# Expert weights of a mixture-of-experts step: each gate-up transfer fills half of the columns of two ring units, each down transfer fills two units

## The chip, the core and the metric

The kernel is one program on one core of a Trainium2 chip. The metric is the device time of one execution in microseconds (us). The engines that matter here are PE (TensorE, the matmuls; PEld is its weight load), SP (SyncE, which issues the large loads), POOL (GpSimd, which issues the indirect row transfers), and the core's 16 DMA engines, which work for all the queues.

## The reference

One inference step of a transformer layer, in float32, for 256 prompt tokens and 8 x 16 sample tokens (384 rows of 1024). After the attention come the experts, which are what the change touches:

```python
def moe_ffn(h, w_router, b_router, w_gate_up, b_gate_up, w_down, b_down):
    ...
    top_val, top_idx = lax.top_k(logits, TOP_K)          # 4 of 32 experts for each row
    gate = jax.nn.softmax(top_val, axis=-1)
    ...
    def expert_block(args):
        tok, e = args
        gu = h[tok] @ w_gate_up[e] + b_gate_up[e]        # 1024 x 2048 weights
        return clamped_swiglu(gu) @ w_down[e] + b_down[e]    # 1024 x 1024 weights
```

Each of the 32 experts has 8 MB of gate-up weights and 4 MB of down weights (1 MB is 1024 KB here), and all of them are used in one step: 384 MB in all.

## The kernel before, in words

**Order of the work.** First come modulation, the input projection, attention and the router (about 370 us of the span), whose weights pass through a ring of six units of 1 MB (`ring`, 128 partitions x 8 KB). Then the expert part runs over blocks i, one expert each, filled with the rows that a table assigns to it; in the run shown there are 32 blocks. The blocks 0 to 3 are wide (96 rows, `WIDE = 4`), those from 4 on are small (64 rows).

**Weights and ring.** An expert is 12 units of 1 MB: gate-up units 0 to 7 and down units 0 to 3. Twelve slots of SBUF hold exactly one expert: gate-up units 0 to 5 in `ring_r` (six slots), gate-up units 6 and 7 in slots 4 and 5 of `ring`, the down units in slots 0 to 3 of `ring` (`gu_slot`, `dn_slot`). A gate-up slot kt holds, for each partition, row kt * 128 + p of the gate-up matrix: 2048 floats, in two parts `f` of 1024. In HBM (`moe_w`, 12 units for an expert, each 128 partitions x 8 KB) a gate-up unit holds one part f for two successive slots: unit 4 f + m has the part f of slots 2 m and 2 m + 1, 4 KB and 4 KB side by side in each partition. The load of one slot (`load_gu(i, expert, j)`) therefore takes 4 KB from unit j // 2 and 4 KB from unit 4 + j // 2, which stand 4 MB apart, for each partition. A down unit is 8 KB per partition on both sides (`load_dn`).

**Who waits for whom.** SP issues all these loads in one order: for each block the eight gate-up units of the next expert (`refill_gu`), then the four down units of this one (`refill_dn`). Ahead of each it waits until PE has used what is in the slot (`gu_unit_used`, `dn_unit_used`). On PE, `expert_block(i)` runs `gate_up(i)`, the turning of the next block's rows (`turn_x(i + 1)`), the down product of the block before (`down_wide` or `down_small(i - 1)`), and the turning of its own activations (`turn_act(i)`). Ahead of each unit's matmuls PE waits for that unit's load (`gu_sem[kt]`, `dn_sem[kt // 2]`), and its last matmul on the unit signals that it is used. ACT and DVE do the activation between, and scale the result rows. POOL gathers the rows of each block (`x_slots` from `h_rows`) and adds the results into `y_sum` by an indirect transfer.

**At the two ends.** Expert 0 is loaded ahead, during the attention, and expert 1 follows as PE uses expert 0. When the last down product is through, its rows are added to `y_sum`, read back (`y_got`) and finished by DVE and ACT.

Of the kernel before, what the change touches and what calls it, by code (L numbers as in the profile page):

```python
# [26 lines left out]
D = 1024  # L27
# [36 lines left out]
R_SLOTS = 6  # L64
# [93 lines left out]
def build(nc, ins, outs):  # L158
# [10 lines left out]
    def sem(name):  # L169
        return stack.enter_context(nc.semaphore(name))  # L170
# [160 lines left out]
            "x2_ready fin_ss fin_root fin_ready fin_stored pool_gate").split():  # L331
        S[name] = sem(name)
    slot_sem = [sem(f"slot_full{s}") for s in range(SLOTS)]
    gu_sem = [sem(f"gu_full{j}") for j in range(GU_UNITS)]
    dn_sem = [sem(f"dn_full{j}") for j in range(DN_UNITS)]
    got_sem = [sem(f"got_rows{n}") for n in range(NT)]
    cache_sem = [sem(f"cache_full{s}") for s in range(2)]
    window_sem = [sem(f"window_full{s}") for s in range(2)]
# [41 lines left out]
    def used_up(eng, key):  # L380

        if key[0] == "ada":
            eng.wait_ge(S["mod_unit_used"], key[1] + 1)
        else:
            filled(eng, "u" if key[0] == "in" else "o", key[1], NT - 1)
# [4 lines left out]
    def gu_slot(j):  # L390

        return ring_r[:, j, :] if j < R_SLOTS else ring[:, BASE_GU[j - R_SLOTS], :]

    def dn_slot(j):

        return ring[:, j, :]

    def gu_used(i, j):

        return i * GU_UNITS + (j + 1)  # L400
# [60 lines left out]
    @block.sync  # L461
    def _(sp):
        nc.sync.dma_start(cT[:, :, :], c_t).then_inc(S["loaded_c"], 16)
        def load_gu(i, expert, j):

            halves = moe_w[bass.ds(expert, 1), 0:GU_UNITS].rearrange("e (f k) p n -> k (e p) f n", f=2)
            src = halves[j // 2, :, :, (j % 2) * D:(j % 2 + 1) * D]
            nc.sync.dma_start(gu_slot(j).rearrange("p (f n) -> p f n", f=2), src).then_inc(gu_sem[j], 16)  # L468

        def load_dn(i, expert, j):  # L470

            src = moe_w[bass.ds(expert, 1), GU_UNITS + j].rearrange("e p n -> (e p) n")
            nc.sync.dma_start(dn_slot(j), src).then_inc(dn_sem[j], 16)  # L473

        def load_cache(b):

            k, slot = b % 2, b % 4
            if b >= 2:
                sp.wait_ge(S["pv_done"], item_no[("mla_s", b - 2, 0)] + 1)
            for dst, src in ((latT[:, k, :, 0:PAST], cache_lat_t[b]), (krT[NOPE:QK, k, 0:PAST], cache_kr_t[b]),  # L480
                             (lat[:, k], cache_lat[b]), (new_lat[:, k], o_lats[0, b])):
                nc.sync.dma_start(dst, src).then_inc(cache_sem[k], 16)
            if b >= 4:
                sp.wait_ge(S["pv_done"], item_no[("swa_s", b // 2 - 2, 0)] + 1)
            for dst, src in ((ck_sT[:, slot, 0:WINDOW], cache_k_t[b]), (cv_s[:, slot], cache_v[b]),
                             (new_v[:, slot], o_vs[0, b, WINDOW - Q_DEC:WINDOW].rearrange("t k d -> t (k d)"))):
                nc.sync.dma_start(dst, src).then_inc(window_sem[b // 2 % 2], 16)

        for n, key in enumerate(units):
            if key == ("out", 0):  # L490
                sp.wait_ge(S["out_stored"], 16 * N_EARLY_OUT)
                sp.wait_ge(S["lat_stored"], 16 * (1 + NB_DEC))
                sp.wait_ge(S["v_swa_ready"], 1)
                filled(sp, "ksT")
                filled(sp, "qT", NT - 1, 1)
                load_cache(0)
                load_cache(1)
            if n >= SLOTS:
                used_up(sp, units[n - SLOTS])
            if key[0] == "ada":  # L500
                group, kt = key[1] // KT, key[1] % KT
                src = ada_w[4 * group:4 * group + 4, kt // 4, :, (kt % 4) * 512:(kt % 4 + 1) * 512].rearrange("n p c -> p n c")
                dst = ring[:, n % SLOTS, :].rearrange("p (n c) -> p n c", n=4)
            elif key[0] == "in":
                src, dst = in_w[key[1]], ring[:, n % SLOTS, 0:KT * IN_COLS]
            else:
                src, dst = out_w[key[1]], ring[:, n % SLOTS, :]
            nc.sync.dma_start(dst, src).then_inc(slot_sem[n % SLOTS], 16)  # L508

        for n in range(2):  # L510
            used_up(sp, units[N_PRE - SLOTS + n])
            load_gu(0, 0, R_SLOTS + n)
        for b in range(2, NB_DEC):
            load_cache(b)
        filled(sp, "oS")
        for j in range(R_SLOTS):
            load_gu(0, 0, j)
        for j in range(DN_UNITS):
            used_up(sp, units[N_PRE - DN_UNITS + j])
            load_dn(0, 0, j)  # L520

        def refill_gu(i, expert):

            for j in range(GU_UNITS):
                sp.wait_ge(S["gu_unit_used"], gu_used(i - 1, j))
                load_gu(i, expert, j)

        def refill_dn(i, expert):

            for j in range(DN_UNITS):  # L530
                sp.wait_ge(S["dn_unit_used"], dn_used(i - 1, j))
                load_dn(i, expert, j)

        sp.wait_ge(S["table_ready"], 1)
        n_ovf = sp.value_load(order[0:1, NBLK:NBLK + 1], min_val=0, max_val=NOVF)

        def expert_of(i):
            return sp.value_load(order[0:1, bass.ds(i, 1)], min_val=0, max_val=NE - 1)  # L538

        refill_gu(1, expert_of(1))  # L540
        with sp.Fori(1, n_ovf + NE - 1) as i:
            refill_gu(i + 1, expert_of(i + 1))
            refill_dn(i, expert_of(i))
        refill_dn(n_ovf + (NE - 1), expert_of(n_ovf + (NE - 1)))
        sp.wait_ge(S["y_stored"], (n_ovf + NE) * 16 + 16)
        for t in range(NT):
            nc.sync.dma_start(y_got[:, t, :], y_sum[t * P:(t + 1) * P, :]).then_inc(got_sem[t], 16)
# [832 lines left out]
    def _(pe):  # L1380
# [345 lines left out]
        def gate_up(i, wide):  # L1726

            pe.wait_ge(S["sel_gu_ready"], i + 1)
            if wide:
                for r in range(NG):  # L1730
                    for j in range(4):
                        ins = nc.tensor.matmul(ps[strip(j), r, :], sel_gu[:, 0:G], piece(gu_bias, r if j < NG else NG),
                                               start=True, stop=False)
            else:
                for r in range(2):
                    for j in range(HALVES):
                        ins = nc.tensor.matmul(ps[half_array(j), r, :], sel_gu[:, :], piece(gu_bias, 2 * j + r),
                                               start=True, stop=False)
            ins.then_inc(S["gu_bias_done"], 1)
            pe.wait_ge(S["xT_ready"], i + 1)  # L1740
            for kt in range(GU_UNITS):
                pe.wait_ge(gu_sem[kt], i * 16 + 16)
                w = gu_slot(kt).rearrange("p (f s n) -> p f s n", f=2, s=2)
                if wide:
                    for r in range(NG):
                        for j in range(4):
                            group, c = (j, r) if j < NG else (r, NG)
                            ins = nc.tensor.matmul(ps[strip(j), r, :], xT[:, kt, strip(group)], piece(w[:, c // 2], c % 2),  # L1748
                                                   start=False, stop=(kt == GU_UNITS - 1))
                else:  # L1750
                    for r in range(2):
                        for j in range(HALVES):
                            ins = nc.tensor.matmul(ps[half_array(j), r, :], xT[:, kt, 0:SMALL], piece(w[:, j], r),  # L1753
                                                   start=False, stop=(kt == GU_UNITS - 1))
                ins.then_inc(S["gu_unit_used"], 1)

        def down_wide(i):
# [13 lines left out]
            ins.then_inc(S["dn_bias_done"], 1)  # L1771
            pe.wait_ge(S["aT_ready"], i + 1)
            for kt in range(KT):
                if kt % 2 == 0:
                    pe.wait_ge(dn_sem[kt // 2], i * 16 + 16)
                w = dn_slot(kt // 2)[:, (kt % 2) * D:(kt % 2 + 1) * D]

                def part(j, half, g):
# [20 lines left out]
        def down_small(i):  # L1799
# [8 lines left out]
            ins.then_inc(S["dn_bias_done"], 1)  # L1808
            pe.wait_ge(S["aT_ready"], i + 1)
            for kt in range(KT):  # L1810
                if kt % 2 == 0:
                    pe.wait_ge(dn_sem[kt // 2], i * 16 + 16)
                w = dn_slot(kt // 2)[:, (kt % 2) * D:(kt % 2 + 1) * D]
                for j in range(HALVES):
                    ins = nc.tensor.matmul(y_bank[0][half_array(j), :], aT[:, kt % 4, half_array(kt // 4)],  # L1815
                                           w[:, j * 512:(j + 1) * 512], start=False, stop=(kt == KT - 1))
                if kt % 2:
                    ins.then_inc(S["dn_unit_used"], 1)
# [101 lines left out]
```

## Time and profile before

| | us |
|---|---|
| median of 3 runs | 1448.55 (1445.28 to 1450.72) |
| the profiled execution, its own time | 1443.32 |
| its span in the trace | 1441.5 |
| PE matmuls busy in the span | 1137.9 (79%) |
| DVE, ACT, POOL busy | 286.9, 192.2, 145.8 |
| HBM read over the span | 471.71 MB |

The profile comes from a single execution, 5 us under the median of the timed ones; times within it are counted from the start of its span. Its page gives the busy time of each engine, the wait that came ahead of each group of instructions and what ended it, and for the DMA queues the packets, their bytes and the time they took. A DMA share of 1.00 means that all 16 engines were busy throughout; packets overlap a little at their ends, so it can read 1.02. Queue q1 is SP's, q0 is that of POOL.

### The profile page before, as it was taken

To read this page: it belongs to the slowest core of one execution; us is meant where nothing else is said; L and a number is where in the kernel's file an instruction comes from. 1 tells how busy PE (TensorE), PEld (TensorE's weight loads), DVE (VectorE), ACT (ScalarE), POOL (GpSimd) and SP (SyncE) were. 2 spreads that over 40 slices of the span, in tenths; PEclk is the share of its full clock that TensorE was granted. 3 is DMA by queue.
4 is the path that set the end of the run, shared out by engine and by line. 5 is a ranking of instruction groups with operands and counts; after the bars stand their busy time and mean duration, and the time that the engine had idled before them with its cause. 6 is when DMAs were issued, how large, how long until landed. Compare 5 with 4: busy or idle time off the path is not lost.

```text
span 1441.5 us, 17464 instructions
## 1 busy us (share of the span) xinstructions
PE 1137.9 (79%) x6346; PEld 482.9 (33%) x6346; DVE 286.9 (20%) x658; ACT 192.2 (13%) x491; POOL 145.8 (10%) x212
## 2 busy tenths in 40 slices
PE   3799899982899998787777777777777777777772
PEld 0686477762344442222222222222222222222220
DVE  0111245547111111111111111111111111111113
ACT  1212454120110001010000000100100000000011
POOL 2003000500001100001100000000010000000000
PEclk9999999985899999999999999999999999999996
DMA  9927753621789999999999999999999999999984
GB/s 317 371 75 281 286 187 108 215 88 62 249 309 377 391 372 399 401 401 401 397 395 398 401 399 400 398 400 396 396 401 384 398 394 401 389 403 396 401 345 144
DMA packets 121622, 480.23 MB, mean 333 GB/s; under 512 B 12486, under 2 KB 15782, under 8 KB 104326
## 3 DMA queue, kind: packets, MB, share of 16 engines
q1 hardware_dynamic: 109280, 449.71, 80.0%
q0 software_dynamic: 8592, 21.95, 6.0%
q10 hardware_dynamic: 3718, 8.13, 1.6%
q8 instruction: 21, 0.34, 0.1%
q14 instruction: 11, 0.09, 0.0%
HBM read 471.71 MB, written 15.65 MB: 338 GB/s over the span
## 4 chain that ended last, share of the span: by engine, by line
SPq 46%; PE 29%; DMA 16%; issue 4%; DVE 4%; ACT 1%; ACTq 0%; DVEq 0%; POOLq 0%
SPq L468 33%; DMA ring_r<-in_moe_w 10%; SPq L473 10%; PE ps L1748 6%; PE ps L1438 4%; PE ps L1647 3%; PE ps L1785 3%; PE ps L1410 2%; PE ps L1753 2%; DMA ring<-in_ada_w 2%; DMA ring<-in_moe_w 2%; PE ps L1549 2%; SPq L538 1%; SPq L508 1%; PE ps L1606 1%
## 5 line engine op out<-in xcount | busy, mean ns | idle before, releaser
L1753 PE MATMUL ps<-ring_r,xT 128*64 128x512 f32 x1344 | 331.4, 619 | 133.0 <-DMA ring_r<-in_moe_w 132.8
L1815 PE MATMUL ps<-ring,aT 128*64 128x512 f32 x896 | 214.5, 601 | 34.8 <-DMA ring<-in_moe_w 34.6
L1753 PEld LDWEIGHTS ps<-ring_r,xT 128*64 128x64 f32 x1344 | 86.9, 139 | 361.5 <-DMA ring_r<-in_moe_w 247.8
L1300 DVE TENSOR_SCALAR glu<-ps 128x512 f32<-128x512 f32 (+1 forms) x32 | 23.2, 724 | 660.8 <-PE ps L1753 578.2
L1753 PE MATMUL ps<-ring,xT 128*64 128x512 f32 x448 | 107.4, 602 | 27.4 <-DMA ring<-in_moe_w 27.4
L903 ACT COPY xT<-ps 128x384 f32<-128x384 f32 x66 | 28.4, 482 | 735.0 <-PE ps L1410 735.0
L663 POOL DMA_INDIRECT y_sum<-y_blk,cur_row x32 | 46.2, 1445 | 783.7 <-DVE y_blk L1329 780.3
L1815 PEld LDWEIGHTS ps<-ring,aT 128*64 128x64 f32 x896 | 56.7, 136 | 173.7 <-DMA ring<-in_moe_w 105.4
L1438 PE MATMUL ps<-ring,hm 128*128 128x240 f32 x288 | 64.0, 386 | 3.7 <-ACT hm L727 3.7
L1748 PE MATMUL ps<-ring_r,xT 128*32 128x512 f32 x576 | 64.6, 608 | 0.0
L1753 PEld LDWEIGHTS ps<-ring,xT 128*64 128x64 f32 x448 | 27.8, 136 | 105.8 <-DMA ring<-in_moe_w 70.4
L1438 PEld LDWEIGHTS ps<-ring,hm 128*128 128x128 f32 x288 | 57.7, 202 | 12.6 <-issue 8.1
L1400 PE MATMUL ps<-ring,cs 128*32 128x512 f32 x192 | 30.4, 734 | 29.5 <-DMA ring<-in_ada_w 29.5
L1326 DVE COPY y_blk<-ps 64x512 f32<-64x512 f32 x28 | 19.4, 693 | 172.3 <-PE ps L1815 172.3
L933 ACT ACTIVATE y_blk<-ps,cur_w 64x512 f32<-64x512 f32 x28 | 19.1, 682 | 219.4 <-PE ps L1815 219.4
L1647 PE MATMUL ps<-ring,hm 128*128 128x256 f32 x192 | 41.7, 380 | 0.7 <-ACT hm L716 0.7
L1785 PE MATMUL ps<-ring,aT 128*32 128x384 f32 (+1 forms) x576 | 42.2, 450 | 0.0
L1647 PEld LDWEIGHTS ps<-ring,hm 128*128 128x128 f32 x192 | 36.4, 190 | 5.8 <-ACT hm L716 0.9
L650 POOL DMA_INDIRECT x_slots<-h_rows,cur_idx x33 | 33.3, 1010 | 29.0 <-POOL cur_idx L646 29.0
L1410 PEld LDWEIGHTS ps<-ident,x_slots 96*128 96x128 f32 x264 | 23.5, 143 | 28.1 <-issue 26.6
L1748 PEld LDWEIGHTS ps<-ring_r,xT 128*32 128x32 f32 x576 | 17.4, 113 | 45.5 <-issue 44.5
L1785 PEld LDWEIGHTS ps<-ring,aT 128*32 128x32 f32 x576 | 28.4, 110 | 12.5
(269 smaller groups left out, 934.7 us busy)
## 6 DMA issues: line engine op xcount, KB each, us to landing
ring<-in_moe_w SPq DMA_DIRECT2D x192, 1024.0 KB, 20.5
ring_r<-in_moe_w SPq DMA_DIRECT2D x192, 1024.0 KB, 22.3
ring<-in_ada_w SPq DMA_DIRECT2D x24, 1024.0 KB, 14.0
ring<-in_in_w SPq DMA_DIRECT2D x6, 960.0 KB, 13.3
latT<-in_cache_lat_t SPq DMA_DIRECT2D x8, 512.0 KB, 3.7
lat<-in_cache_lat SPq DMA_DIRECT2D x8, 512.0 KB, 4.6
ring<-in_out_w SPq DMA_DIRECT2D x4, 1024.0 KB, 12.2
y_sum<-qabs POOLq DMA_DIRECT2D x5, 384.0 KB, 7.9
```

The source lines that it names most:

```text
L468: nc.sync.dma_start(gu_slot(j).rearrange("p (f n) -> p f n", f=2), src).then_inc(gu_sem[j], 16)
L473: nc.sync.dma_start(dn_slot(j), src).then_inc(dn_sem[j], 16)
L650: nc.gpsimd.indirect_dma_start(out=x_slots[:, :], out_offset=None, in_=h_rows, in_offset=bass.IndirectOffsetOnAxis(ap=cur_idx[:, 0:1], axi ...
L663: nc.gpsimd.indirect_dma_start(out=y_sum, out_offset=bass.IndirectOffsetOnAxis(ap=cur_row[0:n_rows, 0:1], axis=0), in_=y_blk[0:n_rows, :], ...
L1400: ins = nc.tensor.matmul(ps[32 * j:32 * j + 32, MOD_BANK, :], cs[:, kt, :], w[:, j, :], start=(kt == 0), stop=(kt == KT - 1))
L1410: return nc.tensor.transpose(out, src, ident[0:n_rows, 0:n_rows])
L1438: ins = nc.tensor.matmul(out[:, 0:IN_COLS], hT[:, kt, t * P:(t + 1) * P], w[:, kt, :], start=(kt == 0), stop=(kt == KT - 1))
L1647: ins = nc.tensor.matmul(out[:, 0:OUT_COLS], mixT[:, kt, t * P:(t + 1) * P], w[:, kt, :], start=(kt == 0), stop=(kt == KT - 1))
L1748: ins = nc.tensor.matmul(ps[strip(j), r, :], xT[:, kt, strip(group)], piece(w[:, c // 2], c % 2), start=False, stop=(kt == GU_UNITS - 1))
L1753: ins = nc.tensor.matmul(ps[half_array(j), r, :], xT[:, kt, 0:SMALL], piece(w[:, j], r), start=False, stop=(kt == GU_UNITS - 1))
L1785: return nc.tensor.matmul(out, stay, w[:, cols], start=False, stop=(kt == KT - 1))
L1815: ins = nc.tensor.matmul(y_bank[0][half_array(j), :], aT[:, kt % 4, half_array(kt // 4)], w[:, j * 512:(j + 1) * 512], start=False, stop=( ...
```

## The change

A gate-up slot is no longer loaded by itself. `load_gu(expert, m)` fills the pair of slots 2 m and 2 m + 1 by two transfers of 1 MB, one for each part f; each reads one whole unit of `moe_w` (8 KB in a row for each partition) and writes 4 KB into each of the two slots. Both count on one semaphore of the pair, and PE waits for both ahead of the pair's first matmul. A down transfer takes two units (2 MB) into two slots. SP waits, ahead of a pair, until PE has used the second unit of it. The layout in HBM, the matmuls and their order stay.

```diff
-    gu_sem = [sem(f"gu_full{j}") for j in range(GU_UNITS)]
-    dn_sem = [sem(f"dn_full{j}") for j in range(DN_UNITS)]
+    gu_sem = [sem(f"gu_full{j}") for j in range(GU_UNITS // 2)]
+    dn_sem = [sem(f"dn_full{j}") for j in range(DN_UNITS // 2)]
...
+    def gu_pair(m):
+
+        return ring_r[:, 2 * m:2 * m + 2, :] if m < R_SLOTS // 2 else ring[:, BASE_GU[0]:BASE_GU[1] + 1, :]
...
-        def load_gu(i, expert, j):
-
-            halves = moe_w[bass.ds(expert, 1), 0:GU_UNITS].rearrange("e (f k) p n -> k (e p) f n", f=2)
-            src = halves[j // 2, :, :, (j % 2) * D:(j % 2 + 1) * D]
-            nc.sync.dma_start(gu_slot(j).rearrange("p (f n) -> p f n", f=2), src).then_inc(gu_sem[j], 16)
-
-        def load_dn(i, expert, j):
-
-            src = moe_w[bass.ds(expert, 1), GU_UNITS + j].rearrange("e p n -> (e p) n")
-            nc.sync.dma_start(dn_slot(j), src).then_inc(dn_sem[j], 16)
+        def load_gu(expert, m):
+
+            for f in range(2):
+                src = moe_w[bass.ds(expert, 1), (GU_UNITS // 2) * f + m].rearrange("e p (k n) -> (e p) k n", k=2)
+                dst = gu_pair(m)[:, :, f * D:(f + 1) * D]
+                nc.sync.dma_start(dst, src).then_inc(gu_sem[m], 16)
+
+        def load_dn(expert, m):
+
+            src = moe_w[bass.ds(expert, 1), GU_UNITS + 2 * m:GU_UNITS + 2 * m + 2].rearrange("e u p n -> (e p) u n")
+            nc.sync.dma_start(ring[:, 2 * m:2 * m + 2, :], src).then_inc(dn_sem[m], 16)
...
-            for j in range(GU_UNITS):
-                sp.wait_ge(S["gu_unit_used"], gu_used(i - 1, j))
-                load_gu(i, expert, j)
+            for m in range(GU_UNITS // 2):
+                sp.wait_ge(S["gu_unit_used"], gu_used(i - 1, 2 * m + 1))
+                load_gu(expert, m)
...
-            for j in range(DN_UNITS):
-                sp.wait_ge(S["dn_unit_used"], dn_used(i - 1, j))
-                load_dn(i, expert, j)
+            for m in range(DN_UNITS // 2):
+                sp.wait_ge(S["dn_unit_used"], dn_used(i - 1, 2 * m + 1))
+                load_dn(expert, m)
...
-                pe.wait_ge(gu_sem[kt], i * 16 + 16)
+                if kt % 2 == 0:
+                    pe.wait_ge(gu_sem[kt // 2], i * 32 + 32)
...
-                if kt % 2 == 0:
-                    pe.wait_ge(dn_sem[kt // 2], i * 16 + 16)
+                if kt % 4 == 0:
+                    pe.wait_ge(dn_sem[kt // 4], i * 16 + 16)
```

The last hunk stands in both `down_wide` and `down_small`; the loads of expert 0 ahead of the experts are paired in the same way.

On SP, in the loop over the blocks, the gate-up loads of the next expert begin with these rows before the change (a row is one instruction; `ISA` and `REGISTER_ALU` prepare addresses and carry the waits):

```order
L525 ISA
L468 ISA [waits gu_unit_used]
L468 DMA ring_r<-in_moe_w 128x2x1024
L525 REGISTER_ALU
L468 ISA [waits gu_unit_used]
L468 DMA ring_r<-in_moe_w 128x2x1024
L525 REGISTER_ALU
L468 ISA [waits gu_unit_used]
L468 DMA ring_r<-in_moe_w 128x2x1024
```

and after it with these:

```order
L531 ISA
L473 ISA [waits gu_unit_used]
L473 DMA ring_r<-in_moe_w 128x2x1024
L473 ISA
L473 DMA ring_r<-in_moe_w 128x2x1024
L531 REGISTER_ALU
L473 ISA [waits gu_unit_used]
L473 DMA ring_r<-in_moe_w 128x2x1024
L473 ISA
L473 DMA ring_r<-in_moe_w 128x2x1024
```

There are as many gate-up transfers as before, of the same size, in half as many waits; both transfers of a pair come behind the wait for its second unit.

On PE, the last down product, `down_small` of block 31, has these rows before (aT are the turned activations):

```order
L1815 MATMUL ps<-ring,aT 64x512 [waits dn_full0]
L1815 MATMUL ps<-ring,aT 64x512 x3
L1815 MATMUL ps<-ring,aT 64x512 [waits dn_full1]
L1815 MATMUL ps<-ring,aT 64x512 x3
L1815 MATMUL ps<-ring,aT 64x512 [waits dn_full2]
L1815 MATMUL ps<-ring,aT 64x512 x3
L1815 MATMUL ps<-ring,aT 64x512 [waits dn_full3]
L1815 MATMUL ps<-ring,aT 64x512 x3
L1407 MATMUL ps<-mod,kind_sel 128x512 [waits aT_ready,gu_emptied]
```

and after:

```order
L1813 MATMUL ps<-bias_parts,sel_dn 64x512 [waits sel_dn_ready,y_side,y_main]
L1813 MATMUL ps<-bias_parts,sel_dn 64x512
L1819 ISA [waits aT_ready]
L1822 MATMUL ps<-ring,aT 64x512 [waits dn_full0]
L1822 MATMUL ps<-ring,aT 64x512 x7
L1822 MATMUL ps<-ring,aT 64x512 [waits dn_full1]
L1822 MATMUL ps<-ring,aT 64x512 x7
```

Behind the last landing stand the matmuls of two units, where there were those of one.

## Rows read from the trace of the kernel before

**Rows 1.** Page: busy share of the DMA engines in 40 slices; SP's queue.

```profile
DMA  9927753621789999999999999999999999999984
...
q1 hardware_dynamic: 109280, 449.71, 80.0%
```

**Rows 2.** Stretch of small blocks: PE, PEld, DVE, ACT, POOL busy; PE clock, DMA share, GB/s.

```profile
600.00:1350.00 750.00, 578.80 (x2604) 167.51 (x2600) 99.31 (x207) 58.39 (x115) 65.04 (x92) 0.99 1.02 398
```

**Rows 3.** Waits of PE in 600:1350: total us, times, longest.

```profile
PE ps L1753 <- DMA ring_r<-in_moe_w: 116.9, 108, 2.1
PE ps L1815 <- DMA ring<-in_moe_w: 29.8, 69, 0.6
PE ps L1753 <- DMA ring<-in_moe_w: 24.4, 40, 0.6
```

**Rows 4.** Timeline of PE, one small block: start, us, engine, line, operation.

```profile
698.35 1.94 PE L1753 MATMUL ps<-ring,xT 128*64 128x512 f32 x8 [0.62 <-DMA ring<-in_moe_w]
700.90 1.94 PE L1753 MATMUL ps<-ring,xT 128*64 128x512 f32 x8 [0.61 <-DMA ring<-in_moe_w]
...
702.77 0.88 PE L1410 MATMUL ps<-ident,x_slots 96*128 96x96 f32 x8
...
703.81 1.89 PE L1815 MATMUL ps<-ring,aT 128*64 128x512 f32 x8
...
708.38 1.94 PE L1815 MATMUL ps<-ring,aT 128*64 128x512 f32 x8 [0.56 <-DMA ring<-in_moe_w]
...
710.88 1.94 PE L1815 MATMUL ps<-ring,aT 128*64 128x512 f32 x8 [0.56 <-DMA ring<-in_moe_w]
...
735.94 0.88 PE L1410 MATMUL ps<-ident,x_slots 96*128 96x96 f32 x8
```

**Rows 5.** Line L468, the gate-up loads: duration of the issue (ns), time to landing.

```profile
L468 SPq DMA_DIRECT2D ring_r<-in_moe_w x192: 372/1694/5629, 266.7 to 1365.8; - x192
...
DMA to landing us min/median/max: 5.3/21.4/25.2
```

**Rows 6.** One down unit by itself, 309:316: packets, bytes, time to landing.

```profile
DMA packets 144, 1.05 MB, mean 150 GB/s; under 512 B 16, under 2 KB 16, under 8 KB 16
...
ring<-in_moe_w SPq DMA_DIRECT2D x1, 1024.0 KB, 4.7
```

**Rows 7.** Cache loads of one sample, 236.8:246 (seven transfers).

```profile
DMA packets 821, 1.28 MB, mean 139 GB/s; under 512 B 114, under 2 KB 404, under 8 KB 820
...
latT<-in_cache_lat_t SPq DMA_DIRECT2D x1, 512.0 KB, 3.7
```

**Rows 8.** Packets in 1060:1066, then in 700:706, each with q1's share.

```profile
DMA packets 506, 2.48 MB, mean 414 GB/s; under 512 B 37, under 2 KB 37, under 8 KB 369
...
q1 hardware_dynamic: 506, 2.48, 101.8%
...
DMA packets 422, 2.51 MB, mean 418 GB/s; under 512 B 37, under 2 KB 37, under 8 KB 195
...
q1 hardware_dynamic: 422, 2.51, 101.5%
```

**Rows 9.** Timeline 375:470, the wide blocks: SP's issues and PE.

```profile
386.12 2.95 SPq L468 DMA_DIRECT2D ring<-in_moe_w  x2
401.24 13.24 SPq L468 DMA_DIRECT2D ring_r<-in_moe_w  x6
...
397.18 16.72 PE L1748 MATMUL ps<-ring_r,xT 128*32 128x512 f32 x144
413.73 5.32 PE L1748 MATMUL ps<-ring,xT 128*32 128x512 f32 x48
```

**Rows 10.** Median time from issue to landing in 400:420 and in 440:460.

```profile
ring_r<-in_moe_w SPq DMA_DIRECT2D x6, 1024.0 KB, 8.0
...
ring_r<-in_moe_w SPq DMA_DIRECT2D x4, 1024.0 KB, 10.8
```

**Rows 11.** Chain that ended last, its piece over the last down units.

```profile
1380.56 20.49 DMA ring<-in_moe_w
...
1401.09 1.96 PE ps L1815 x8
...
1403.21 8.22 DMA ring<-in_moe_w
...
1411.47 1.96 PE ps L1815 x8
```

More of the change, by code:

```diff
@@ L511, in _ @@
             used_up(sp, units[N_PRE - SLOTS + n])
-            load_gu(0, 0, R_SLOTS + n)
+        load_gu(0, R_SLOTS // 2)
         for b in range(2, NB_DEC):
@@ L515, in _ @@
         filled(sp, "oS")
-        for j in range(R_SLOTS):
-            load_gu(0, 0, j)
-        for j in range(DN_UNITS):
-            used_up(sp, units[N_PRE - DN_UNITS + j])
-            load_dn(0, 0, j)
+        for m in range(R_SLOTS // 2):
+            load_gu(0, m)
+        for m in range(DN_UNITS // 2):
+            for j in (2 * m, 2 * m + 1):
+                used_up(sp, units[N_PRE - DN_UNITS + j])
+            load_dn(0, m)
         def refill_gu(i, expert):
-            for j in range(GU_UNITS):
-                sp.wait_ge(S["gu_unit_used"], gu_used(i - 1, j))
-                load_gu(i, expert, j)
+            for m in range(GU_UNITS // 2):
+                sp.wait_ge(S["gu_unit_used"], gu_used(i - 1, 2 * m + 1))
+                load_gu(expert, m)
         def refill_dn(i, expert):
-            for j in range(DN_UNITS):
-                sp.wait_ge(S["dn_unit_used"], dn_used(i - 1, j))
-                load_dn(i, expert, j)
+            for m in range(DN_UNITS // 2):
+                sp.wait_ge(S["dn_unit_used"], dn_used(i - 1, 2 * m + 1))
+                load_dn(expert, m)
         sp.wait_ge(S["table_ready"], 1)
@@ L1810, in down_small @@
             for kt in range(KT):
-                if kt % 2 == 0:
-                    pe.wait_ge(dn_sem[kt // 2], i * 16 + 16)
+                if kt % 4 == 0:
+                    pe.wait_ge(dn_sem[kt // 4], i * 16 + 16)
                 w = dn_slot(kt // 2)[:, (kt % 2) * D:(kt % 2 + 1) * D]
```

## Prediction

> **What bounds the kernel now.** I read the page first, then the table of stretches for the small blocks, then the waits, then one block of the timeline. The slices show the DMA engines full from the 12th slice to the 39th, and SP's queue takes 80% of all their time [rows 1]. From 600 to 1350 us the engines read 1.02 busy at 398 GB/s, while PE is busy 578.80 of 750 us [rows 2]. In that stretch PE waits for the weights: 116.9 + 24.4 us in gate-up, 29.8 us in down, never more than 2.1 us at a time [rows 3]. SP, asked for its waits in the same stretch, has none: it never waits there until PE is through with a slot. It is held inside the DMA instruction itself, whose median is 1694 ns where it takes 372 ns when nothing holds it, and a unit lands 21.4 us (median) after its issue [rows 5]. So some eight units are queued ahead of PE on the slowest DMA engine, and the weights' flow through that engine sets the pace.
>
> The pace itself is in the timeline [rows 4]. PE starts a gate-up unit every 2.55 us (698.35, 700.90) and a down unit every 2.50 (708.38, 710.88), with 1.94 us of work in each. One block to the next is 735.94 - 702.77 = 33.17 us. Eight gate-up units and four down units make 8 x 2.55 + 4 x 2.50 = 30.4; the other 2.8 us are those in which POOL's gather and add pass through the same engines. A check on the whole: from the first refill that finds the queue empty, at 401.24 [rows 9], 364 units remain (240 gate-up, 124 down). 240 x 2.55 + 124 x 2.50 + 31 x 2.8 = 1009, and with some 2 us until the first bytes flow the last would land at 1412; it lands at 1403.21 + 8.22 = 1411.4 [rows 11]. So the slowest engine has no idle time to speak of from 401 to 1411, and what matters is the time of a byte, the start of this flow, and what comes behind its end.
>
> **Gate-up transfers: the time of a byte.** They keep their number and size. What could change is the packet. A down unit by itself shows 128 packets of 8 KB and 16 small ones [rows 6], so an 8 KB run on both sides goes as one packet. The changed gate-up load has 8 KB in a row in HBM, but 4 KB and 4 KB in SBUF. The load of `latT` has that shape: in HBM a row of 4 KB per partition, in SBUF two rows of 2 KB. Its window holds 820 - 404 = 416 packets of 2 KB or more [rows 7] (820 are under 8 KB, 404 under 2 KB). `krT` makes 32 of them (2 KB on 32 partitions), `lat` 128, which leaves 256 for the 128 partitions of `latT`: two each. The packet follows the shorter run. So the gate-up loads stay 256 packets of 4 KB, and I cost this edit at 0. What it would be with 8 KB packets is a rival below. That the two 4 KB pieces are now neighbours in HBM could help only if the reads held the engines back; the down units, read in whole rows, gain only 0.05 us per MB, which is less than the 8 x 0.014 us that half as many packets save (priced in the next part), so nothing is left for the place of the reads. The Trainium skill, in "DMA: Bandwidth & Descriptors", section "Latency and other measured facts", reports that copies between HBM tensors run at half rate when rows stand 4 MiB apart; the two parts f stand that far apart before the change and not after, and by that rule gate-up would gain much. This trace does not agree: its gate-up units come at 2.55 us beside 2.50 for down.
>
> **Down transfers: half as many.** In the flow 62 transfers go away, each with one small packet on each engine [rows 6]. A price for it: with 332 packets of 4 KB and 137 of 8 KB in 97.7 us (101.8% of 16 x 6), and 158 and 227 in 97.4 us [rows 8], a 4 KB packet takes 0.1645 us and an 8 KB one 0.3146. Two small less one large is 0.014 us, the price of a packet without its bytes. 62 x 0.014 = **-0.9 us**, between 0 and that.
>
> The Trainium skill ("DMA: Bandwidth & Descriptors", "Anatomy of one DMA", SWDGE) fits a transfer's time as about 2.0 us plus its bytes over 436 GB/s, and for that it advises large transfers. By it a down pair would take 6.8 us in place of 8.8, and 62 of them would save some 124 us. A lone unit agrees (4.7 us here [rows 6], 4.4 by the fit); the queued units at 2.50 us [rows 4] don't, as the fixed part lies under the transfer ahead.
>
> **The waits in pairs, in mid-flow: 0.** A unit waits up to 2.55 us for its mate to land and 1.94 us until the mate is used, 4.5 us more before its slot is asked for again. Of the 33.17 us of a turn 21.4 lie between issue and landing and 1.94 in PE's use; the remaining 9.8 are the cover, which loses 4.5 and keeps 5.3 us. PE keeps pace too: a pair is 3.9 us of work every 5.1. At the change from gate-up to down it needs 703.81 - 700.90 - 1.94 = 0.97 us between two units [rows 4]; 3.9 + 0.97 = 4.87 still ends ahead of the next pair's landing at 5.0. Without this cover every us of lateness would come 28 times.
>
> **The start of the flow: +2.6 us.** Between the loads of expert 1 (the last two issued from 386.12) and the refill at 401.24 the queue runs dry [rows 9]. That refill follows PE's first unit of block 1; its spacing is (13.24 - 0.37) / 5 = 2.57 us. After the change the first refill waits for the second unit, so it comes 2.57 us later. In what follows the landing takes 8.0 us, then 10.8 [rows 10], against 4.7 for an unqueued unit: the queue holds over 3 us of work from the start, so issues in pairs don't let it run dry again, and nothing takes the 2.6 us back. If the engines had slack in the wide blocks, where PE sets the pace, it would be 0: bounds 0 and +2.6, and the growing landing times make me take the upper.
>
> **The end of the flow: +3.2 us.** Now the last unit of block 30 lands at 1401.05, PE uses it for 1.96 us, SP issues the last transfer at 1403.21, it lands at 1411.43, and PE ends 2.0 us later [rows 11]. In pairs: the first pair of block 30 is complete 5.0 us ahead of 1401.05, used at 1399.9, and its slots' refill is issued at 1400.05. It lands 4.7 + 2.5 = 7.2 us later, at 1407.3, and the second pair, issued at 1405.1 (1401.09 + 3.9 + 0.15), at 1412.3 by either limit. The present last unit took 0.4 us over its 2.5 because of POOL's add; with this 1412.7. That is +1.3, and PE then has two units to do in place of one, +1.94. Nothing covers this: the add, the read back and the final norm stand in line behind it.
>
> **The loads ahead of the experts: 0.** Expert 0's down units are issued once both slots of a pair are free, the first of each pair later than now by one unit of the output projection. They are first needed behind block 1's gate-up, at 413.73 + 5.32 = 419 us [rows 9], and the slices of DMA time show the engines nearly idle in between (the digits 2 and 1 ahead of the long row of 9) [rows 1].
>
> **Sum.** 0 - 0.9 + 2.6 + 3.2 = **+4.9 us** on the profiled execution's 1443.3, thus 1448.2. On the median of 1448.55, 5 us above that execution, it is **1453.5 us**, +0.34%. About 0.5% (7 us) is what a measurement can tell from no change here.
>
> **Rivals.**
> *Larger packets* (10%). If the gate-up loads did go as 8 KB packets, each unit would gain 2.55 - 2.50 = 0.05 us by the timeline, up to 8 x 0.014 = 0.11 by the packets: 240 units, -12 to -27 us, with the +4.9 some 1427 to 1441, likeliest 1440. Against it stand the two packets per partition of `latT`.
> *Each transfer pays a start of its own* (1%), the skill's rule as a mechanism here: 4.7 - 2.5 = 2.2 us per transfer less, times 62, 136 us less, about 1317. The 2.50 us rhythm speaks against it.
> *The start shift is absorbed, the end costs less* (12%): +0 to +2, 1449 to 1451.
> *PE falls behind and the queue runs dry* (13%), the slower side. In pairs PE's pauses double (up to about 4 us where gather and add pass), and its clock, 0.99 of full in this stretch [rows 2], may fall to the lower level more often after them. At the lower level a block is 12 x 1.94 = 23.3 us more. From 5.3 us of lateness on (the 8 us in which PE idles in a block, 33.17 - 12 x 1.94 - 2 x 0.97, are eaten first) the cover is gone and the DMA engines idle: a block wholly at the low clock costs 23.3 - 8 - 5.3 = 10 us. One or two such blocks: 1463 to 1473. Short falls cost nothing.
> *The forecast* holds 64%, its own range 1450 to 1457.
>
> **Chances.** Faster takes the packets, the start rule and a little of luck: 0.13. Slower: the dry queue and the upper edge of the forecast, 0.15. Same: 0.72. The range 1438 to 1459 takes in the likeliest point of the larger packets and leaves out the dry queue and the start rule, 14 in 100, and the edges.
>
> **What the profile would show.** SP's queue has 992 packets fewer for 62 transfers less in the flow, some 1024 with expert 0's, near 108,250 in all, if packets stay; some 33,000 fewer would be the rival's. PE's units start 1.94 us apart within a pair, pairs 5.1 and 5.0 us apart, and a block takes 33.1 to 33.2 us. SP still has no waits for PE in 600:1350. The first refill after the gap comes 2.6 us later, and from the last landing to PE's end there are 3.9 us. The prediction is wrong if a pair's rhythm differs from 5.1 by more than 0.05 us, if SP's waits for PE come up in mid-flow, or if POOL's 2.8 us per block change with the size of the transfers around them.

## The result

The changed kernel takes 1455.34 us (median of 9 runs, 1451.45 to 1459.39), the kernel before 1446.18 (9 runs). The ratio is 1.0057, 95% interval [1.0038, 1.0076]: by the ratio 8 us slower, where 4.9 were forecast, and just beyond the 0.5% that was drawn as the line of "no change". The profiled execution has a span of 1456.0 us beside 1441.5.

The page of the changed kernel, the lines that answer to [rows 1]:

```profile
DMA  9928743531579999999999999999999999999982
...
q1 hardware_dynamic: 108256, 449.71, 79.0%
```

SP's queue has 1024 packets fewer: the small packets of 64 transfers, 16 each. Had the gate-up loads gone in 8 KB packets, 32768 more would be missing. In the stretch of [rows 2] (PE, PEld, DVE, ACT, POOL busy; PE clock, DMA share, GB/s):

```profile
600.00:1350.00 750.00, 591.18 (x2596) 187.65 (x2598) 99.27 (x207) 58.39 (x115) 62.65 (x89) 0.93 1.02 398
```

The DMA side reads as before, 1.02 and 398 GB/s; what moved is the granted clock, 0.93 in place of 0.99. PE's timeline of one block, answering to [rows 4], shows where:

```profile
694.70 3.65 PE L1760 MATMUL ps<-ring_r,xT 128*64 128x512 f32 x16 [1.47 <-DMA ring_r<-in_moe_w]
702.47 5.35 PE L1760 MATMUL ps<-ring_r,xT 128*64 128x512 f32 x16 [4.12 <-DMA ring_r<-in_moe_w]
707.65 3.60 PE L1760 MATMUL ps<-ring,xT 128*64 128x512 f32 x16
...
712.48 3.65 PE L1822 MATMUL ps<-ring,aT 128*64 128x512 f32 x16
717.48 3.65 PE L1822 MATMUL ps<-ring,aT 128*64 128x512 f32 x16 [1.34 <-DMA ring<-in_moe_w]
...
722.59 3.65 PE L1760 MATMUL ps<-ring_r,xT 128*64 128x512 f32 x16 [0.32 <-DMA ring_r<-in_moe_w]
727.71 3.65 PE L1760 MATMUL ps<-ring_r,xT 128*64 128x512 f32 x16 [1.47 <-DMA ring_r<-in_moe_w]
```

A row is now a pair. Gate-up pairs start 5.12 us apart (722.59, 727.71), down pairs 5.00 (712.48, 717.48), twice the old rhythm (5.10, 5.00) to within 0.02 us. The pair behind POOL's transfers comes after a pause of 4.12 us and takes 5.35 us instead of 3.65: part of it runs at the lower of the two clock levels, 1.2 GHz and not 2.4 (granted clock 0.68 from 702.4 to 707.7). SP's waits for PE in mid-flow, which had no row before, are few and short (total us, times, longest):

```profile
SPq L473 <- PE ps L1760: 23.9, 11, 4.1
```

The start, answering to [rows 9], on SP and on PE:

```profile
395.15 1.27 SPq L473 DMA_DIRECT2D ring<-in_moe_w  x2
410.51 11.55 SPq L473 DMA_DIRECT2D ring_r<-in_moe_w  x6
```

```profile
403.63 16.95 PE L1755 MATMUL ps<-ring_r,xT 128*32 128x512 f32 x144
```

From PE's first gate-up matmul of block 1 to the first refill there are now 410.51 - 403.63 = 6.9 us; before, 401.24 - 397.18 = 4.1. And the end, from the chain that ended last, answering to [rows 11]:

```profile
1383.05 24.59 DMA ring<-in_moe_w
...
1407.69 3.68 PE ps L1822 x16
...
1411.52 10.13 DMA ring<-in_moe_w
...
1421.70 6.25 PE ps L1822 x16
```

The last transfer lands at 1421.65 and PE works 6.25 us behind it. It was 1.96. PE's last two pairs stand like this; over the last one its granted clock is 0.59 (same columns as in [rows 2]):

```profile
1414.09 3.65 PE L1822 MATMUL ps<-ring,aT 128*64 128x512 f32 x16 [0.90 <-DMA ring<-in_moe_w]
1421.70 6.22 PE L1822 MATMUL ps<-ring,aT 128*64 128x512 f32 x16 [3.95 <-DMA ring<-in_moe_w]
```

```profile
1421.60:1428.00 6.40, 6.30 (x18) 1.76 (x20) 0.00 (x0) 0.00 (x0) 0.18 (x1) 0.59 0.00 0
```

The 14.5 us between the two spans divide like this. 6.5 arose ahead of block 1 (403.63 against 397.18), and whether they belong to the change was a question for the experiments. Of the other 8.0, which is what the timed runs show, 2.8 are the later refill, 0.9 the flow from the refill to the last landing (1411.42 - 401.24 = 1010.2 us before, 1421.65 - 410.51 = 1011.1 after) and 4.3 stand behind the last landing. But the flow has to be cut once more, where the last down unit of block 30 lands: at 1380.56 + 20.49 = 1401.05 before [rows 11], at 1383.05 + 24.59 = 1407.64 after. Up to there the flow is 2.7 us shorter than before (997.1 in place of 999.8), and from there to the last landing 3.7 us longer (14.0 in place of 10.4). Counted from PE's start of block 1 that unit lands 1003.9 us later before and 1004.0 after. So by these two profiles the late refill has been made good on the way, and all of the 8 us lie in the last stretch: 3.7 ahead of the last landing and 4.3 behind it.

### The profile page after: what moved, and what is told of

The parts are those of the page before. It is cut to its first block, busy times and chain, and to the rows that moved or that the text cites. A ratio compares the mean times of both kernels' runs of the same rounds, so it can differ in the third digit from the quotient of the medians.

```text
span 1456.0 us, 17097 instructions
## 1 busy us (share of the span) xinstructions
PE 1158.2 (80%) x6346; PEld 508.0 (35%) x6346; DVE 287.2 (20%) x658; ACT 192.2 (13%) x491; POOL 145.8 (10%) x212
## 3 DMA queue, kind: packets, MB, share of 16 engines
q1 hardware_dynamic: 108256, 449.71, 79.0%
## 4 chain that ended last, share of the span: by engine, by line
PE 33%; SPq 31%; DMA 28%; DVE 4%; issue 3%; ACT 1%; ACTq 0%; DVEq 0%; POOLq 0%
SPq L473 23%; DMA ring_r<-in_moe_w 22%; PE ps L1755 6%; PE ps L1760 6%; SPq L478 5%; PE ps L1444 4%; PE ps L1653 3%; PE ps L1792 3%; DMA ring<-in_moe_w 2%; DMA ring<-in_ada_w 2%; PE ps L1416 2%; PE ps L1555 2%; SPq L513 1%; PE ps L1612 1%; PE ps L1406 1%
## 5 line engine op out<-in xcount | busy, mean ns | idle before, releaser
L1760 PE MATMUL ps<-ring_r,xT 128*64 128x512 f32 x1344 | 357.6, 682 | 150.4 <-DMA ring_r<-in_moe_w 150.4
L1760 PEld LDWEIGHTS ps<-ring_r,xT 128*64 128x64 f32 x1344 | 101.4, 155 | 394.0 <-DMA ring_r<-in_moe_w 208.7
L1822 PE MATMUL ps<-ring,aT 128*64 128x512 f32 x896 | 206.6, 604 | 36.2 <-DMA ring<-in_moe_w 35.2
L1822 PEld LDWEIGHTS ps<-ring,aT 128*64 128x64 f32 x896 | 60.5, 138 | 165.1 <-issue 98.2
L1760 PE MATMUL ps<-ring,xT 128*64 128x512 f32 x448 | 101.2, 593 | 0.0
L1444 PEld LDWEIGHTS ps<-ring,hm 128*128 128x128 f32 x288 | 57.5, 201 | 12.6 <-issue 8.1
L1760 PEld LDWEIGHTS ps<-ring,xT 128*64 128x64 f32 x448 | 30.9, 137 | 67.2 <-issue 55.3
L1792 PEld LDWEIGHTS ps<-ring,aT 128*32 128x32 f32 x576 | 28.3, 110 | 12.6
## 6 DMA issues: line engine op xcount, KB each, us to landing
ring_r<-in_moe_w SPq DMA_DIRECT2D x192, 1024.0 KB, 21.7
ring<-in_out_w SPq DMA_DIRECT2D x4, 1024.0 KB, 12.6
```

The lines of the kernel that those rows point to most:

```text
L1444: ins = nc.tensor.matmul(out[:, 0:IN_COLS], hT[:, kt, t * P:(t + 1) * P], w[:, kt, :], start=(kt == 0), stop=(kt == KT - 1))
L1792: return nc.tensor.matmul(out, stay, w[:, cols], start=False, stop=(kt == KT - 1))
```

## The experiments

The theory: the flow between the ends is set by the slowest DMA engine and does not feel the pairs; the first refill waits for one more unit, and PE has one more unit to do behind the last landing. The rival: pairs cost something in every block. A second rival stood in the prediction, that the late refill is made good; no run was made for it alone, but the profiles answer it.

**Each half alone.** `dn_pairs` pairs only the down units, `gu_pairs` only the gate-up slots. Of each edit the part in SP's loop is shown; the loads of expert 0, the semaphores and PE's waits go with it:

```diff
 # dn_pairs, against the kernel before
...
-            for j in range(DN_UNITS):
-                sp.wait_ge(S["dn_unit_used"], dn_used(i - 1, j))
-                load_dn(i, expert, j)
+            for m in range(DN_UNITS // 2):
+                sp.wait_ge(S["dn_unit_used"], dn_used(i - 1, 2 * m + 1))
+                load_dn(expert, m)
...
 # gu_pairs, against the kernel before
-            for j in range(GU_UNITS):
-                sp.wait_ge(S["gu_unit_used"], gu_used(i - 1, j))
-                load_gu(i, expert, j)
+            for m in range(GU_UNITS // 2):
+                sp.wait_ge(S["gu_unit_used"], gu_used(i - 1, 2 * m + 1))
+                load_gu(expert, m)
...
```

> Only the down units go two to a transfer; gate-up stays slot by slot. Theory (the two ends cost, the flow between them does not change): the first refill after the gap comes as before, the flow from it to the last landing keeps its 1010 us within 1, and behind the last landing PE has two units, 3.9 us or up to 6.2 at the lower clock, in place of 2.0. Sum +3 to +5 us against the kernel before. Rival (pairs cost in every block, through PE's pauses or through SP's longer issues): +9 us, spread over the blocks.

> Only the gate-up slots go in pairs; down stays unit by unit. Theory: the first refill of expert 2 comes 2.6 to 2.8 us after where it would, nothing at the end, +2.6 us against the kernel before; the clock falls once per block as in the changed kernel and costs nothing while the DMA queue is full. Rival (what moved the changed kernel lies in the gate-up pairs in every block): +6 to +9 us, with SP waiting for PE in mid-flow and the flow longer than 1010 us.

`gu_pairs`: ratio 1.0020 [1.0003, 1.0037], some +2.9 us. `dn_pairs`: 1.0041 [1.0019, 1.0062], +5.9 us where 3 to 5 were expected. Together 8.8, the change's 8.2 within the intervals. In `gu_pairs` the refill comes at 413.30, 6.7 us behind PE's start at 406.62, and PE ends 1.96 us behind the last landing; in `dn_pairs` it is the other way round, 406.72 - 402.70 = 4.0 us at the start. Its chain at the end:

```profile
1383.34 21.37 DMA ring<-in_moe_w
...
1404.75 8.81 PE ps L1816 x32
...
1413.72 10.27 DMA ring<-in_moe_w
...
1424.03 3.68 PE ps L1816 x16
```

The last pair ran at full clock here, 3.68 us. But the two pairs of block 30 took 8.81 us in place of 2 x 3.65, part of them at the lower clock (0.81 granted), and the refills wait for them. In this one profile the flow is 1424.0 - 406.72 = 1017.3 us, 5 more than in any other profile with 4 KB rows, where it was expected within 1 us of 1010. The trace places much of it: block 30's last down pair lands at 1409.62, 1002.9 us behind the refill, where the other profiles have 997 to 1002, and the last landing comes 14.4 us behind it in place of 10.4. So the end holds 4.0 of the excess, and with PE's 3.7 us in place of 2.0 it holds 5.7 in all, beside the 5.9 of the timed runs.

**Loads and waits by the unit at the ends only.** `hybrid` is the changed kernel with the refill of expert 2 and the down units of the last two blocks slot by slot (PE still waits for expert 2 by the pair); `dn_pairs_tail` is `dn_pairs` with the same end (the last lines of this cut of SP's part; the first are `hybrid`'s alone):

```diff
+        refill_gu_slots(2, expert_of(2))
+        refill_dn(1, expert_of(1))
+        with sp.Fori(2, n_ovf + NE - 2) as i:
...
+        refill_dn_slots(n_ovf + (NE - 2), expert_of(n_ovf + (NE - 2)))
+        refill_dn_slots(n_ovf + (NE - 1), expert_of(n_ovf + (NE - 1)))
```

> The changed kernel, with loads slot by slot at the two ends only: the refill of expert 2 (the first after the gap) and the down units of the last two blocks, on which PE waits unit by unit. Pairs in all the blocks between. Theory: both costs go, within 1.5 us of the kernel before, 7 to 9 us less than the changed one. Rival (the cost lies in the blocks between): it stays 6 us or more over the kernel before.

> Down units in pairs, gate-up slot by slot, and the down units of the last two blocks loaded and waited for unit by unit. Theory (all of the price of the down pairs lies at the end): the time of the kernel before within 1.5 us, 2.6 us from the last bytes to PE's end. Rival (the down pairs lengthen the flow in every block): it stays 4 us or more over the kernel before, with the end as short as before.

`hybrid`: 1.0006 [0.9988, 1.0023], so most of the 8 us are gone, with pairs in the blocks between and the clock at 0.93 there. That excludes the rival by which pairs cost in every block, but since both ends are repaired at once it does not say which end the 8 us belong to. `dn_pairs_tail`: 1.0020 [0.9998, 1.0042], +2.9 us where at most 1.5 was expected; its interval reaches from no change to the whole price of `dn_pairs`, so the timed runs decide nothing here. Its profile speaks for the theory: from refill to last landing 1414.74 - 403.40 = 1011.3 us, then 1.96 us of PE. I take it as weaker support than `hybrid`.

**The two kernels once more.**

> The kernel before, profiled once more. Theory (the 6 us by which the changed kernel's experts began late are the run's and not the change's): the first gate-up begins between 366 and 376 us, and from there on the times repeat: 34.5 us to the refill after the gap, some 1010 us of flow, 2.6 us from the last bytes to PE's end. Rival (the early part of the kernel before always ends at 367 us): 366.7 us again, and the late start is a third cost of the change.

> The changed kernel once more, with a profile. Theory: 37.8 us from the first gate-up to the refill after the gap (3 more than before), some 1010 us of flow, and behind the last landing 4 us at the full clock or near 7 at the lower one; about +8 us against the kernel before. Rival: the low clock in the last pair was a chance of one run, then 4 us here.

The kernel before had its first gate-up matmul 2.1 us later than in its first profile, the changed one again late, at 374.48 (372.75 in its first profile). `after_again` was timed at 1.0055 [1.0035, 1.0076]. The low clock in the last pair came again: 5.38 us behind the landing, between the 4 of the full clock and the 7 that were expected of the lower one.

```profile
1412.58 10.42 DMA ring<-in_moe_w
...
1423.04 5.38 PE ps L1822 x16
```

Over all profiles with 4 KB rows (us; "unit 30" is the last down unit of block 30, whose landing `gu_pairs` does not show and where it is reckoned from the second unit's):

| kernel | first gate-up | PE's start of block 1 to the refill | refill to unit 30's landing | that to the last landing | last landing to PE's end |
|---|---|---|---|---|---|
| before | 366.75 | 4.1 | 999.8 | 10.4 | 2.0 |
| before_again | 368.82 | 4.2 | 1001.6 | 10.4 | 2.0 |
| dn_pairs_tail | 368.99 | 4.0 | 1000.3 | 11.0 | 2.0 |
| dn_pairs | 372.37 | 4.0 | 1002.9 | 14.4 | 3.7 |
| gu_pairs | 376.12 | 6.7 | about 998.3 | about 12.2 | 2.0 |
| hybrid | 374.91 | 4.0 | 1000.5 | 11.9 | 2.0 |
| after | 372.75 | 6.9 | 997.1 | 14.0 | 6.3 |
| after_again | 374.48 | 6.6 | 997.2 | 14.3 | 5.4 |

The second column follows the edit at the start: the refill does come 2.4 to 2.8 us later. The third one takes it back. The two together, from PE's start of block 1 to unit 30's landing, are 1003.9 to 1006.9 us in the five profiles with the early refill and 1003.9 to about 1004.9 in the three with the late one. The loads of expert 2 show where: in `gu_pairs` the fourth, the second of its pair, is issued at 419.17, 12.6 us behind PE's start of block 1, and lands 7.1 us later; before, it is issued at 408.96, 11.8 us behind that start, and lands 8.1 us later. So it lands 19.7 and 19.9 us behind PE's start. In mid-flow `hybrid`, with the refill repaired, and the changed kernel turn the rows of the same block (the matmuls on `x_slots`) at the same distance from PE's start of block 1, 647.37 - 405.29 = 242.1 and 646.01 - 403.63 = 242.4 us:

```profile
405.29 16.69 PE L1783 MATMUL ps<-ring_r,xT 128*32 128x512 f32 x144
647.37 0.88 PE L1444 MATMUL ps<-ident,x_slots 96*128 96x96 f32 x8
```

```profile
646.01 0.88 PE L1416 MATMUL ps<-ident,x_slots 96*128 96x96 f32 x8
```

What is left is the end. The last two columns together are 12.4 us before, and 0.6 more in `dn_pairs_tail`, 1.5 in `hybrid`, some 1.8 in `gu_pairs`, 5.7 in `dn_pairs`, 7.9 and 7.3 in the changed kernel; the timed runs give 2.9, 0.9, 2.9, 5.9, 8.2 and 8.0. So `gu_pairs`, expected to cost nothing at the end, can owe its price to the end too: PE does two gate-up units behind the last gate-up landing and begins block 30's down product 1406.36 - 1401.68 = 4.7 us behind it, where it was 1394.03 - 1391.08 = 2.9, and the last refills wait for that product. That reading rests on the traces alone; no run repairs the start and leaves the end.

The first column doesn't separate cleanly: 366.8 to 372.4 without gate-up pairs, 372.8 to 376.1 with them. `hybrid` has the pairs ahead of the experts as well and is timed within 0.23% of the kernel before, so they cost at most some 3 us there. With 8 KB rows slot by slot the start was as late as 376.00, and `rows16k_ends` below, with pairs ahead of the experts, began its first gate-up at 368.34. So pairs do not force a late start; whether they make one likelier stays open.

**The disputed price, a packet.** `rows8k` is the kernel before, with another layout in HBM, so that a gate-up slot is one unit, 8 KB in a row on both sides. Its edit in the load, and in the order in which the host lays the weights out:

```diff
-            halves = moe_w[bass.ds(expert, 1), 0:GU_UNITS].rearrange("e (f k) p n -> k (e p) f n", f=2)
-            src = halves[j // 2, :, :, (j % 2) * D:(j % 2 + 1) * D]
-            nc.sync.dma_start(gu_slot(j).rearrange("p (f n) -> p f n", f=2), src).then_inc(gu_sem[j], 16)
+            src = moe_w[bass.ds(expert, 1), j].rearrange("e p n -> (e p) n")
+            nc.sync.dma_start(gu_slot(j), src).then_inc(gu_sem[j], 16)
...
-    gu = i["w_gate_up"][0].reshape(NE, 4, 2, P, 2, 2, 512).transpose(0, 5, 1, 3, 2, 4, 6)
+    gu = i["w_gate_up"][0].reshape(NE, 4, 2, P, 2, 2, 512).transpose(0, 1, 2, 3, 5, 4, 6)
```

> The kernel before, with the gate-up weights laid out so that each slot is one unit with 8 KB in a row in HBM and in SBUF: one packet per partition in place of two, no pairs, waits as before. Theory (the packet follows the shorter of the two runs, and each packet has a price of its own): gate-up units start 2.50 us apart in place of 2.55, 32768 packets fewer, 240 x 0.05 = 12 us less than before, at most 27. Rival (the rate is that of the bytes, or HBM reads set it): the same time as before within 3 us.

> The kernel with 8 KB rows, slot by slot, once more beside the next one on one chip. Theory: 0.9% under the kernel before again (1.0 to 1.2 us less would be noise), flow near 998 us.

0.9906 [0.9881, 0.9931], and 0.9896 [0.9869, 0.9923] the second time: 14 to 15 us less than before, the best kernel of this study. Its page and PE's timeline:

```profile
q1 hardware_dynamic: 76512, 449.71, 78.4%
```

```profile
664.18 1.94 PE L1752 MATMUL ps<-ring_r,xT 128*64 128x512 f32 x8 [0.50 <-DMA ring_r<-in_moe_w]
666.67 1.94 PE L1752 MATMUL ps<-ring,xT 128*64 128x512 f32 x8 [0.55 <-DMA ring<-in_moe_w]
```

109280 - 76512 = 32768 packets fewer, and gate-up units start 2.49 us apart. The flow is 1405.39 - 406.45 = 998.9 us, 11 to 13 less. Per engine 240 x 8 packets are gone from it, so a packet without its bytes costs 0.006 to 0.007 us here; I had 0.014 from the shares of busy time, and 0.006 by the timeline's 0.05 us. The busy time itself did fall as priced, by 80.0% of 1441.5 less 78.4% of 1436.0 = 27 us, 0.013 for each of 2048 packets on an engine, but the flow gave back only half of it. The changed kernel reads the same 8 KB in a row in HBM and writes them as 4 KB and 4 KB, and the kernel before reads 4 KB and 4 KB and writes 8 KB in a row; both made 4 KB packets. So a row at one end alone is worth nothing: both ends of the run count.

**Larger rows in pairs.** `rows16k` has the changed kernel's pairs and waits, one transfer of 2 MB for each with 16 KB in a row; `rows16k_ends` has slot by slot loads and waits at the two ends. Of `rows16k` the gate-up load is shown; the down load and the layout in HBM change alike:

```diff
-            for f in range(2):
-                src = moe_w[bass.ds(expert, 1), (GU_UNITS // 2) * f + m].rearrange("e p (k n) -> (e p) k n", k=2)
-                dst = gu_pair(m)[:, :, f * D:(f + 1) * D]
-                nc.sync.dma_start(dst, src).then_inc(gu_sem[m], 16)
+            src = moe_w[bass.ds(expert, 1), m].rearrange("e p n -> (e p) n")
+            nc.sync.dma_start(gu_pair(m).rearrange("p k n -> p (k n)"), src).then_inc(gu_sem[m], 16)
...
```

> The changed kernel's pairs and waits, but every pair is one transfer of 2 MB with 16 KB in a row on both sides, by another layout in HBM. Theory (a packet has a price of its own, about 0.006 us on the slowest engine by the run with 8 KB rows, and its size follows the run): if packets go up to 16 KB, there are some 25,000 of them for the experts, the flow is 19 us shorter than with 4 KB rows, and the time is 8 to 12 us below the kernel before; if 8 KB is the largest, some 49,000, and 4 to 6 us below it. Rival (the gain of the 8 KB rows came from the place of the reads, not from packets): no packet count matters and the time is that of the 8 KB rows plus the 8 us of the pairs whatever the count.

> 16 KB rows in pairs, with slot by slot loads and waits at the two ends only (the refill of expert 2, and the down units of the last two blocks). Theory (the pairs cost 8 us at the two ends and nothing between): 6 to 9 us less than with 16 KB rows in pairs throughout, thus 1.0 to 1.2% under the kernel before, level with the 8 KB rows slot by slot or up to 3 us better. Rival (with SP now waiting for PE in mid-flow the pairs hold the flow back there): it stays 3 us or more behind the 8 KB rows slot by slot.

`rows16k`: 0.9950 [0.9929, 0.9971], `rows16k_ends`: 0.9927 [0.9896, 0.9957]. Packets of 16 KB do exist: 48864 in SP's queue, 24576 fewer for the experts than with 8 KB and 3072 fewer for 192 transfers less. But the flow did not become 19 us shorter: 1411.45 - 412.60 = 998.9 us, the same as with 8 KB rows (998.9, and 998.7 the second time). That part of my expectation failed, and the ratio came out within its interval as the rival had it, the 8 KB rows plus the 8 us of the pairs (0.9963). Where no transfer of POOL interferes, though, the larger packets still gain: pairs land and start 4.9 us apart, where 2 x 2.49 = 4.98 are the rhythm with 8 KB.

```profile
656.39 3.65 PE L1758 MATMUL ps<-ring_r,xT 128*64 128x512 f32 x16
661.29 3.65 PE L1758 MATMUL ps<-ring_r,xT 128*64 128x512 f32 x16 [1.25 <-DMA ring_r<-in_moe_w]
```

So it is not true that no packet count matters, but the block takes the gain back: the pairs beside POOL's transfers start 6.43 and 6.69 us apart (693.95, 700.38, 707.07), and a block takes 710.65 - 677.98 = 32.7 us, as with 8 KB. The waits of SP in 600:1350 show what else is different:

```profile
SPq L471 <- PE ps L1758: 445.8, 94, 9.1
SPq L476 <- PE ps L1820: 184.8, 46, 7.7
```

SP, held by the full queue before (1694 ns for an issue [rows 5], 333 here), now waits for PE to free the slots. That fits the rival, that in pairs the ring itself has become short, but no run here took that wait away, and the DMA share in that stretch is still 1.01, so what 16 KB would bring with a deeper ring stays open. The flow of `rows16k_ends` is 1400.46 - 403.72 = 996.7 us, 2 less. The repair of the ends brought 3 us in the ratio, 6 to 9 were expected, and the intervals overlap. Beside the 8 KB rows slot by slot, 0.9896 on the same chip, `rows16k_ends` is 0.0031 or some 4 us behind; that is what the rival of its expectation says, though these intervals overlap as well.

## Why the prediction was right, and where it was off

- **Nothing from the gate-up transfers.** Right: 4 KB packets as before (108256 in all, "near 108,250" forecast), pairs 5.12 and 5.00 us apart. The reading of `latT`'s packets decided this ahead of the run, and `rows8k` shows the larger packets would have been worth 14 us, within the 12 to 27 of that rival, at its lower end.
- **Half the down transfers, -0.9 us.** The mechanism is there (1024 packets), its price was put at double: 62 x 0.0065 = 0.4 us.
- **The waits in mid-flow, 0.** The size is right: `hybrid` keeps the pairs there and is level, and from PE's start of block 1 to unit 30's landing the changed kernel takes 1004.0 and 1003.9 us, the kernel before 1003.9 and 1005.8. The way to it is not. SP was to keep 5.3 us of cover and to have no waits for PE in 600:1350, and such waits were named as a sign of being wrong; they came up, 23.9 us in 11 times, up to 4.1 us. The cover was used up at those times and the DMA engines did not idle (share 1.02), since some 20 us were queued (21.7 us from issue to landing). With 8 KB rows SP waits in the same stretch for 68 us, with 16 KB for 631, at shares of 1.02 and 1.01. So the step "the cover is gone and the DMA engines idle", on which the rival of the dry queue rests, is wrong by the whole queue.
- **The start, +2.6 us.** The delay of the refill is right (2.8 by the trace), its price is not shown: it is gone when the fourth load of expert 2 lands, and from PE's start of block 1 to unit 30 nothing of it is left. The step that failed is "nothing takes the 2.6 us back". Only the first load of a pair comes late, and in the wide blocks PE sets the pace of the issues, the condition that the prediction had named for a price of 0. `gu_pairs`, 2.9 us slower, does not prove the term, because it changes the end as well (1.8 us by its trace).
- **The end, +3.2 us.** This is the term that was mis-sized. Measured are 7.9 us (7.3 in the second profile), from unit 30's landing to PE's end. Two things are in it. The last landing was reckoned 1412.7 - 1401.05 = 11.7 us behind unit 30's and came 14.0 behind it: the last transfer landed 10.13 us after its issue where the sum has 7.2 plus 0.4 for POOL's add. That add was issued at 1413.59, beside this transfer, and no run took it away, so its part stays open. And PE's second unit behind the landing was counted at full clock, 1.94 us more, where 4.3 and 3.4 us more were measured, because PE stood idle for 3.95 us (4.03 in the second profile) ahead of this pair and then ran partly at the lower clock. The sentence that failed is "Short falls cost nothing": true in mid-flow, not at the end, where PE's work and the refills that wait for it lie on the path. `dn_pairs`, 5.9 us against 3 to 5 expected, has 5.7 us in the same place.
- **The dry queue.** It didn't come, though the condition that I named for it (the clock falling more often) did, with a pause of some 4 us in each block. The eight idle us of a block took it up, as reckoned.
- **Rows 4 MB apart.** In the load before only the two parts of a row stood 4 MB apart; from one partition to the next it was 8 KB, so this load was hardly a case of rows 4 MB apart. The change put the parts side by side, and the rhythm stayed, 5.12 for a pair.

Sum forecast 4.9, measured 8.2 [5.5, 11.0]. The time, 1455.34, lay in the range and in the likeliest case's own 1450 to 1457; only the side of the 0.5% line on which it fell, by a hair, had been given no more than 0.15. Part of this is luck: the forecast had 1.7 us too much ahead of the last stretch (2.6 - 0.9, where the traces show about nothing) and 4.7 too little in it, and the two errors point opposite ways.

## What to carry to other kernels

Look at both sides of a transfer before counting on longer rows: the packets follow the shorter run, and the trace tells it beforehand if any load of that shape exists in it. Merging transfers that already queue up saves next to nothing and delays by one unit every point at which the queue is empty. Where other work still sets the pace the delay can be made good, as at the start here; where the flow ends nothing makes it good, so keep single units there. A pause that PE can afford in mid-flow may still lower its clock; the price is due where its next work lies on the path.

## What the runs showed of the hardware that was not expected

How much SP can queue ahead is not a number of bytes, nor of transfers; it grew when the packets became fewer. Line of the gate-up loads, time from issue to landing: 21.4 us (median) with 4 KB packets [rows 5], and with 8 KB packets, for transfers of the same size,

```profile
DMA to landing us min/median/max: 4.8/28.6/31.3
```

28.6 us, where SP already waits for slots now and then (45.4 us of gate-up waits in 600:1350). With 16 KB it stays at 28.1, and there the twelve slots are the limit. Packets of 16 KB still quicken the undisturbed rhythm, 4.9 us for 2 MB in place of 4.98, but with pairs little of it reached the flow (998.9 and 996.7 us beside 998.9 and 998.7).

PE's clock felt the pairs although its work did not grow: pauses of some 4.1 us once in each block go with a mean granted clock of 0.93, pauses of at most 2.1 us [rows 3] with 0.99. Between them the longest pause alone does not tell it: 3.1 us go with 0.99 in `before_again` (a single time) and with 0.94 in `gu_pairs`, 3.2 us with 0.97 in `rows8k`. The Trainium skill, in "TensorE: Matmul & The Clock Gate", section "HAM oscillation — how this bites in real kernels", describes a kernel whose clock fell again at each wait for a load; the trace agrees (after the pause of 4.12 us the pair took 5.35 us, after 3.95 us 6.22, in place of 3.65), and shows as well that this is free as long as the loads and not PE set the pace.
